# Another order of the steps in a software-pipelined stick-breaking attention

### Which function is being tuned?

```python
def stick_breaking(q, k, v, q_pos, k_pos):
    z = jnp.einsum('bqhd,bkhd->bhqk', q.astype(f32), k.astype(f32)) * (D_HEAD ** -0.5)
    mask = k_pos[None, :] < q_pos[:, None]
    log_stay = jnp.where(mask, jax.nn.log_sigmoid(-z), 0.0)
    csum = jnp.cumsum(log_stay, axis=-1)
    after = csum[..., -1:] - csum
    w = jnp.where(mask, jnp.exp(jax.nn.log_sigmoid(z) + after), 0.0)
    return jnp.einsum('bhqk,bkhd->bqhd', w.astype(v.dtype), v)
...
    att = from_blocks(lax.map(lambda a: stick_breaking(a[0], k, v, a[1], pos),
                              (to_blocks(q), pos.reshape(-1, Q_BLOCK))))
```

### What does the change do?

Three of the engines' loops run the same instructions, with the same waits, in another order. TensorE issues the suffix sums of step `it - 3` ahead of the scores of step `it`; VectorE forms the difference of step `it - 3` first in its iteration, ahead of min and max; ScalarE takes the second Exp of step `it - 3` first, ahead of the first Exp, the Ln and the copy of step `it`. GpSimd's loop stays.

```diff
@@ pe_stick
             for it in range(NS + 4):
-                if it < NS:
-                    if it >= 2:
-                        pe.wait_ge(a_sp, it - 1)
-                    if it < NP:
-                        pe_z(pe, it)
-                    else:
-                        pe_sample_z(pe, it)
                 s = it - 3
                 if 0 <= s < NS:
                     m, c0, c1 = area(s)
...
                     mm.then_inc(a_s, 1)
+                if it < NS:
+                    if it >= 2:
+                        pe.wait_ge(a_sp, it - 1)
+                    if it < NP:
+                        pe_z(pe, it)
+                    else:
+                        pe_sample_z(pe, it)
                 if 0 <= it - 4 < NS:
                     pe_w_v(pe, it - 4)
@@ dve_stick
             for it in range(NS + 6):
+                s = it - 3
+                if 0 <= s < NS:
+                    dve.wait_ge(a_s, s + 1)
+                    z = cut(zs[s % 5], s)
+                    dve.scalar_tensor_tensor(z, cut(PS[:, 4:6, :], s), -1.0, z, ALU.mult, ALU.add).then_inc(a_t, 1)
                 if it < NS:
                     dve.wait_ge(a_z, 2 * it + 2)
...
                     dve.tensor_tensor(x, cut(zps(s), s), x, ALU.max).then_inc(a_sp, 1)
-                s = it - 3
-                if 0 <= s < NS:
-                    dve.wait_ge(a_s, s + 1)
-                    z = cut(zs[s % 5], s)
-                    dve.scalar_tensor_tensor(z, cut(PS[:, 4:6, :], s), -1.0, z, ALU.mult, ALU.add).then_inc(a_t, 1)
@@ act_stick
             for it in range(NS + 3):
+                s = it - 3
+                if 0 <= s < NS:
+                    act.wait_ge(a_t, s + 1)
+                    x = cut(zs[s % 5], s)
+                    act.activation(x, x, ACT.Exp).then_inc(a_w, 1)
                 if it < NS:
                     act.wait_ge(a_min, it + 1)
...
-                s = it - 3
-                if 0 <= s < NS:
-                    act.wait_ge(a_t, s + 1)
-                    x = cut(zs[s % 5], s)
-                    act.activation(x, x, ACT.Exp).then_inc(a_w, 1)
```

### Where does the old version spend its time?

One profiled execution on the slowest core, in us unless ns is written; L12 is line 12 of the kernel. 1 busy time (PEld: TensorE's weight loads), 2 busy tenths in 40 slices (PEclk: granted clock), 3 DMA queues, 4 the chain that ended last, 5 costly groups with the idle time before them and its releaser, 6 DMA issues.

```text
span 2865.2 us, 38334 instructions
## 1 busy us (share of the span) xinstructions
PE 2677.9 (93%) x16253; PEld 2458.3 (86%) x16253; DVE 1211.8 (42%) x1559; ACT 681.7 (24%) x938; POOL 1176.5 (41%) x973
## 2 busy tenths in 40 slices
PE   5999988899999999999979996799999999999998
PEld 4998744479999999999966996567999999999998
DVE  4113255543433333333354999465343333333334
ACT  3111266632110101010123871255120101010100
POOL 4332255524444434343425234473443434343431
PEclk7999988889999999999999998899999999999999
DMA  4101210011111111111112010300111111111101
GB/s 169 60 30 46 86 34 1 1 61 45 45 44 44 44 44 44 47 44 51 38 65 67 30 44 30 40 25 23 69 45 45 44 47 45 50 43 48 44 30 61
DMA packets 96240, 134.03 MB, mean 47 GB/s; under 512 B 17393, under 2 KB 81969, under 8 KB 95634
## 3 DMA queue, kind: packets, MB, share of 16 engines
q1 hardware_dynamic: 95570, 115.41, 12.7%
q10 hardware_dynamic: 576, 17.30, 1.5%
HBM read 113.16 MB, written 18.73 MB: 46 GB/s over the span
## 4 chain that ended last, share of the span: by engine, by line
PE 74%; DVE 12%; ACT 6%; issue 4%; POOL 2%; SPq 1%; DMA 0%; another core or an unknown queue 0%; DVEq 0%; POOLq 0%; ACTq 0%
PE PS L256 61%; ACT reach L1200 3%; PE PS L842 2%; PE PS L1142 1%; PE PS L854 1%; PE PS L1169 1%; DVE xT L344 1%; DVE rbuf L333 1%; PE PS L1111 1%; ACT rbuf L313 1%; ACT hid L315 1%; DVE sp L924 1%; DVE zs L929 1%; DVE score L1270 1%; DVE reach L1298 1%
## 5 line engine op out<-in xcount | busy, mean ns | idle before, releaser
L1635 POOL TENSOR_TENSOR w_sp<-stage,ones 128x512 fp32r<-128x512 f32 x372 | 393.8, 1090 | 1405.9 <-PE PS L256 1349.9
L256 PE MATMUL PS<-h,w_sp 128*128 128x352 f32 (+1 forms) x5256 | 875.5, 326 | 53.3 <-POOL w_sp L1639 22.9
L256 PEld LDWEIGHTS PS<-h,w_sp 128*128 128x128 f32 (+1 forms) x5256 | 857.5, 190 | 64.1 <-issue 25.3
L256 PE MATMUL PS<-hid,w_sp 128*128 128x352 f32 x4608 | 756.5, 324 | 19.6 <-DVE xT L344 19.6
L256 PEld LDWEIGHTS PS<-hid,w_sp 128*128 128x128 f32 x4608 | 743.5, 188 | 28.3 <-DVE xT L344 28.3
L256 PE MATMUL PS<-hz,w_sp 128*128 128x352 f32 x3456 | 567.7, 323 | 0.0
L256 PEld LDWEIGHTS PS<-hz,w_sp 128*128 128x128 f32 x3456 | 558.7, 188 | 0.0
L1639 POOL TENSOR_TENSOR w_sp<-stage,w_sp 128x512 fp32r<-128x512 f32 x372 | 523.3, 1437 | 0.0
L344 DVE TENSOR_TENSOR xT<-PS,xT 128x1056 f32<-128x1056 f32 x256 | 318.8, 1255 | 336.3 <-PE PS L256 336.3
L313 ACT ACTIVATE rbuf<-rbuf 128x1056 f32<-128x1056 f32 x64 | 69.8, 1090 | 1259.2 <-DVE rbuf L333 1259.2
L333 DVE SCALAR_TENSOR_TENSOR rbuf<-PS,rstd 128x1056 f32<-128x1056 f32 x64 | 80.5, 1258 | 505.3 <-PE PS L256 505.2
(11 more groups left out here) (256 smaller groups left out, 1930.6 us busy)
## 6 DMA issues: line engine op xcount, KB each, us to landing
stage<-in_w_ffn SPq DMA_DIRECT2D x64, 1024.0 KB, 5.1
stage<-in_w_in_even SPq DMA_DIRECT2D x10, 1024.0 KB, 5.0
stage<-in_w_in_odd SPq DMA_DIRECT2D x10, 1024.0 KB, 5.0
x_spill<-xT ACTq DMA_DIRECT2D x2, 4224.0 KB, 11.7
xT<-x_spill ACTq DMA_DIRECT2D x2, 4224.0 KB, 13.6
xtok<-in_x_prompt SPq DMA_DIRECT2D x8, 512.0 KB, 7.6
stage<-in_w_out_even SPq DMA_DIRECT2D x4, 1024.0 KB, 9.0
stage<-in_w_out_odd SPq DMA_DIRECT2D x4, 1024.0 KB, 13.3
```

The lines of the kernel that those rows point to most:

```text
L256: mm = pe.matmul(out[0:m, c, :], lhs, rhs(k, b)[:, c * CH:(c + 1) * CH], start=(k == 0 and n == 0), stop=(k == nk - 1 and n == 2))
L1635: pool.tensor_tensor(w_sp[:, s, 0, q:q + 512], stage[:, s, q:q + 512], ones[:, 0:1].to_broadcast([P, 512]), ALU.mult).then_inc(w_hi_done, 1)
```

### How long did it take before?

| | |
|---|---|
| time, median of 3 runs | 2863.28 us (2862.89 to 2864.86) |
| profiled execution, its own time | 2866.98 us |
| its span in the trace | 2865.2 us |
| busy over the span | TensorE 93%, VectorE 42%, ScalarE 24%, GpSimd 41% |
| the stick-breaking stage, about 350 to 606 us | 53 steps |
| busy in 400 to 450 us | TensorE 41.29, VectorE 29.60, ScalarE 33.53, GpSimd 27.54 us; granted clock 0.90 |
| one full-width operation, mean | VectorE min 1.23, max 1.22, difference 1.22; ScalarE Exp 1.06, Ln 1.06, copy 1.01, second Exp 1.05; GpSimd split 1.05 + 2.37 us |

### Did it help?

Change in run time: -1.7%.

The changed kernel takes 2814.78 us (median of 4 runs, 2812.75 to 2818.48), the kernel before 2864.07 us beside it: a ratio of 0.9825, 95% interval 0.9806 to 0.9844. That is 49 us less where 26 were forecast; the range began at 2827 us.

A forecast was written before the change was run, and what follows sets the result against it. The prediction took TensorE's four matmul groups, about 4.6 us (4.7 with gaps), to bound a full-width step after the change; 19 us from full-width and 7 us from narrower steps made 26 us off 2865, so 2838 us, between 2827 and 2852.

The forecast's parts named there:

- The loop that bounds a full-width step before, about 5.5 us: Stick-breaking stage: carry, scores, cap, max, difference and carry again set the old full-width step, 0.96 + 1.11 + 1.07 + 1.22 + 1.14.
- The gain reaches the end: After the stick-breaking stage the output projection follows, bound by TensorE, so the stage's 26 us gain shortens the whole time.
- What is left is TensorE's four groups of matmuls: New full-width step bounded by TensorE's suffix sums, scores, product with V and carry: about 4.6 us, 4.7 with small gaps.
- The bound: Loop over two steps through max, GpSimd's split, suffix sums, difference, cap, max: 8.3 us, 4.2 a step, under TensorE's 4.6.
- 0.8 us for each of 24 full-width steps, 19 us: Gain in the stick-breaking stage from its 24 full-width steps: about 0.8 us each, 19 us of the 26.
- 0.25 us for each narrower step, 7 us: Gain from the stage's 29 narrower steps, already close to TensorE's sum: perhaps 0.25 us each, 7 us of the 26.
- A ceiling of 35.5 us, the waits for the difference: TensorE waits 35.5 us in the stage for the difference; taken as the most that can be had, above the 26.
- The danger named, scores queued behind the split,: Scores wait behind suffix sums needing GpSimd's split; 0.4 us added to every step would give about 2884 us; slower: 0.05.

### Why was the prediction right about the loop and wrong about the size?

The main cause of the measured 49 us: the order of before put five operations into one loop of one step, which TensorE and VectorE went round by turns: scores, cap (VectorE's min), max, difference (z minus the suffix sums) and carry (the column sums kept in PSUM); with the suffix sums ahead of the scores and the difference ahead of the cap, that loop is gone, and full-width steps fall from 5.34 to 3.88 us, narrower ones from 4.23 to 3.80 us. With VectorE's old order alone put back (the difference behind the max) the changed kernel takes 2957.7 us, with TensorE's alone (the scores ahead of the suffix sums) 2884.7 us, both slower than the 2864 us of before.

- *The loop that bounds a full-width step before, about 5.5 us.* Right for a plain step: 5.10, 5.38 and 5.56 us in the third pair of heads. That the mean of all 24 is 5.34 us is partly luck, as it mixes short steps beside narrower ones (3.97 and 4.27 us) with steps in which the clock fell to its lower level (7.16 us).
- *The gain reaches the end.* Right: the stage ends 47.6 us earlier, the span is 48.4 us shorter.
- *What is left is TensorE's four groups of matmuls, 1.20 + 1.11 + 1.08 + 1.20 = 4.6 us, 4.7 with gaps.* This is the first step that failed. With GpSimd's split (of the softplus into two parts) shortened, so that nothing else held TensorE, the four full-width groups took 4.13 us, start to start. The durations of neighbouring groups in a timeline overlap at the ends, so adding them counts the overlaps twice: in that run the durations 1.10 + 1.13 + 1.08 + 1.19 add up to 4.50 us, and the pieces of the chain (0.94 + 1.06 + 1.01 + 1.12) to 4.13. The other 0.1 us is mainly the suffix sums, 1.10 us right behind the carry and not 1.20. The Trainium skill, in "TensorE: Matmul & The Clock Gate", section "Step-by-step: what each phase is for", says that the drain of one matmul overlaps the fill of the next; by that rule the sum of durations is too long, and the trace agrees, 4.50 against 4.13 us.
- *The bound.* The loop through GpSimd's split was forecast at 8.3 us over two steps, 4.2 a step, and left as the lower of two bounds. It is the one that the chain shows where full-width steps follow each other, 8.38 us over two steps; with the split 0.47 us longer it was 8.83 us. TensorE's floor lies 0.06 us a step below it.
- *0.8 us for each of 24 full-width steps, 19 us.* Measured 1.46 us, 35 us. Part is the floor. Part is that the 24 are no stretch of equal steps, since in one iteration the engines work on four different steps: in the third pair of heads the six full-width ones took 3.97, 4.27, 5.10, 5.38, 7.16 and 5.56 us before, and 3.04, 3.34, 3.74, 4.65, 3.91 and 4.47 after. And part is the clock: the step of 7.16 us, in which the clock fell to its lower level, gave 3.25 us, most of what the six gave beyond 0.8 us each.
- *0.25 us for each narrower step, 7 us.* Measured 0.43 us over the 24 of the prompt, 10 us. "Close to TensorE's sum" was judged with the overcounted sum; and here too the clock had a part: in the second pair of heads two of the six narrower steps took 5.36 and 5.05 us before, with the granted clock at 0.50 from 425 to 430 us, and 4.10 and 4.17 us with the old order kept and TensorE's waits filled. How much each of the two weighs, the runs do not show.
- *A ceiling of 35.5 us, the waits for the difference.* Wrong as a ceiling: 49 us came. A wait bounds what that one wait gives; it leaves out the other waits, and the time that matmuls took longer at the lower clock.
- *The clock.* The forecast had no term for it, which put it at nothing; this is the second step that failed. In the kernel before the granted clock was 0.84 over the stage: TensorE fell to the lower of its levels, 1.2 instead of 2.4 GHz (0.50 in the records), after waits of about 1.2 to 2.1 us, and a group of scores took 2.08 instead of 1.13 us. After, it was 0.92. With the old order kept and those waits filled with matmuls by zeros the clock was 0.97 between 400 and 550 us, and the kernel took 2858.2 us, 6.9 us less (ratio 0.9974, 0.9965 to 0.9984). So about 7 of the 49 us can be had by the clock alone. The new order's own share through the clock is an estimate, some 7 to 12 us: with the waits filled lower-clock stretches remained, and the pair of heads that gained most fell from 58.07 to 54.95 us, four times 3.1. The clock is no rival to the order: that pair took 48.10 us in the changed kernel, at a granted clock of 0.93 where the filled waits gave 0.97. The Trainium skill, in "TensorE: Matmul & The Clock Gate", section "What's actually happening", names the same two levels and says that activity releases the throttle; filling the waits bears that out.
- *The danger named, scores queued behind the split,* is there in small: 10.7 us of waits for the split at the suffix sums. It cost less than the old waits.
- *ScalarE's move* had no price of its own in the forecast. With its old order alone put back the kernel takes 2829.9 us (median of five runs from 2826.4 to 2846.5): about 15 us hang on it, since the product with V waits for the second Exp and the carry stands behind that product.

What the loop through GpSimd still holds back is read from pairs of heads at a granted clock of 1.00: 46.2 us in the changed kernel, 47.7 with GpSimd's split 0.47 us longer, 43.7 with the split shortened, so about 10 us in four pairs. The whole time shows the shorter split (2805.0 us) but not the longer (2813.3 us), whose cost in the profiled execution was made up by a higher clock elsewhere in the stage. What stays open: the exact share of the clock in the 49 us, as no run had the old order at full clock throughout.

### What carries over to other kernels?

In a pipeline of several engines, write down for each candidate order the loops that close through the engines' program orders, and how many steps one round of each spans: a loop of 5.4 us that spans one step is worse than one of 8.4 us that spans two. Floors of TensorE are read from the starts of successive groups of matmuls, or from a chain that stays on it, not from a sum of their durations; and a total of waits on one producer is no ceiling for what an order can give. Moves on several engines that break one loop are tried together: here two of the three, undone alone, gave a kernel slower than the one before.

### What did the runs show of the hardware?

TensorE's granted clock fell after quite short waits: 1.69 us idle, and the next scores took 2.08 instead of 1.13 us. About 0.6 to 1.4 us of matmuls by zeros in such a wait, on a 64 x 64 corner of the array, brought the clock from between 0.86 and 0.90 (windows of 50 us) up to 0.97, though waits of up to 1.7 us remained. Four operations of 256 elements on GpSimd took 1.51 us where one of 1024 took 1.04 us, 0.16 us more for each further piece.
